# Attention units over both heads of a pair, DRAM casts of cache and w_out, a longer first K piece, and gate loads inside the projections

**Trace summary.** The page is one execution under the profiler, slowest core; times in us unless marked ns, Lnnn a source line. Parts: engine busy times, 40 slices in busy tenths (PEclk is TensorE's granted clock), DMA queues, the critical chain, the costliest instruction groups (busy, mean ns, idle before and its releaser), DMA issues.

```text
span 1215.0 us, 20635 instructions; the slowest of 8 cores (1202.4 to 1215.0 us)
## 1 busy us (share of the span) xinstructions
PE 1021.3 (84%) x6807; PEld 592.2 (49%) x6872; DVE 559.8 (46%) x915; ACT 457.1 (38%) x791; POOL 291.5 (24%) x305
## 2 busy tenths in 40 slices
PE   0459998999999898789999268889897797889996
PEld 0125444555554343345644146667675575644442
DVE  1237322565665601684166325555655454314343
ACT  2225332445453233442122125645555455521211
POOL 1114111222345611231033402423423322100000
PEclk9879999999999999899999669989999999899998
DMA  9777223233352399009800787899988977223332
GB/s 221 138 141 146 76 75 106 77 132 129 124 171 91 67 214 165 3 1 151 137 1 1 90 105 111 135 138 141 141 123 121 144 131 124 61 105 139 139 143 74
DMA packets 134950, 137.63 MB, mean 113 GB/s; under 512 B 42928, under 2 KB 122032, under 8 KB 129424
## 3 DMA queue, kind: packets, MB, share of 16 engines
q0 software_dynamic: 74320, 55.50, 34.9%
q1 hardware_dynamic: 60528, 80.82, 21.8%
HBM read 165.18 MB, written 26.54 MB: 158 GB/s over the span
## 4 chain that ended last, share of the span: by engine, by line
PE 62%; DMA 17%; DVE 7%; issue 7%; ACT 5%; POOL 1%; DVEq 0%; ACTq 0%; SPq 0%; POOLq 0%
PE ps L607 30%; PE ps L741 10%; PE ps L680 5%; DMA arena<-w_in 4%; PE ps L605 4%; PE ps L653 4%; DMA arena<-vscr 3%; PE ps L669 3%; DMA arena<-cv 3%; DMA v_own<-arena 2%; PE ps L591 1%; ACT arena L839 1%; DMA arena<-ck 1%; PE ps L617 1%; DMA arena<-b_s 1%
## 5 line engine op out<-in xcount | busy, mean ns | idle before, releaser
L607 PE MATMUL ps<-arena 128*128 128x512 bf16 (+1 forms) x2122 | 489.9, 385 | 64.9 <-DVE arena L900 32.5
L607 PEld LDWEIGHTS ps<-arena 128*128 128x128 bf16 (+1 forms) x2176 | 210.0, 99 | 311.9 <-issue 82.2
L1120 POOL TENSOR_TENSOR arena<-arena 128x512 f32<-128x512 f32 (+1 forms) x68 | 100.8, 1483 | 324.5 <-ACT arena L783 324.5
L680 PE MATMUL ps<-arena 128*128 128x344 bf16 (+1 forms) x768 | 151.2, 327 | 21.4 <-DMA arena<-w_in 13.3
L839 ACT ACTIVATE arena<-ps 128x512 bf16<-128x512 f32 x160 | 94.5, 593 | 158.0 <-PE ps L653 157.6
L921 DVE TENSOR_TENSOR arena<-arena 128x256 f32<-128x256 f32 (+1 forms) x68 | 68.1, 1001 | 150.2 <-ACT arena L783 149.0
L741 PE MATMUL ps<-arena 128*128 128x512 bf16 (+1 forms) x565 | 125.1, 382 | 5.3 <-DVE arena L1062 4.8
L1017 DVE TENSOR_TENSOR arena<-arena 128x512 bf16<-128x512 bf16 x160 | 76.7, 481 | 106.2 <-ACT arena L839 105.5
L653 PE MATMUL ps<-arena 128*128 128x64 bf16 (+2 forms) x592 | 104.7, 307 | 4.2 <-DVE arena L993 3.4
L680 PEld LDWEIGHTS ps<-arena 128*128 128x128 bf16 x768 | 80.5, 106 | 51.8 <-issue 24.3
L669 PE MATMUL ps<-arena 128*128 128x128 bf16 (+2 forms) x736 | 86.3, 264 | 21.9 <-DMA arena<-vscr 12.4
(11 more groups left out here) (108 smaller groups left out, 984.7 us busy)
## 6 DMA issues: line engine op xcount, KB each, us to landing
arena<-w_in POOLq DMA_DIRECT2D x10, 2048.0 KB, 25.2
arena<-x_halo SPq DMA_DIRECT2D x16, 1024.0 KB, 7.8
arena<-x_own SPq DMA_DIRECT2D x16, 1024.0 KB, 5.4
vscr<-arena SPq DMA_DIRECT2D x48, 192.0 KB, 2.3
arena<-w_in POOLq DMA_DIRECT2D x8, 1024.0 KB, 17.8
arena<-ck POOLq DMA_DIRECT2D x32, 256.0 KB, 8.9
arena<-cv POOLq DMA_DIRECT2D x32, 256.0 KB, 10.9
y_own<-arena SPq DMA_DIRECT2D x8, 1024.0 KB, 4.3
```

The source lines that it names most:

```text
L607: ins = E.matmul(out=nbank(k)[0:nt, :], lhsT=xnT[:, j, t0:t0 + nt], rhs=W[:, j, :], start=(j == 0), stop=(j == 15))
L680: ins = E.matmul(out=gbank(g), lhsT=WG[w % 3][:, j, cs:cs + 128], rhs=xnT[:, j, t0:t0 + nt], start=(j == 0), stop=(j == 15))
L1120: E.tensor_tensor(out=rt_.rearrange("p (h f) -> p h f", h=8)[0:nt], in0=raw_.rearrange("p (h f) -> p h f", h=8)[0:nt], in1=C, op=ALU.mult) ...
```

**Timings so far.**

| what | value |
|---|---|
| busy, share of the span: PE, DVE, ACT, POOL | 84%, 46%, 38%, 24% |
| granted clock, mean of a core | 0.945 to 0.950 |
| q0, the queue of GpSimd's casting DMAs | 74,320 packets, 55.50 MB written, 34.9% of 16 engines' span |
| q1, the other DMAs | 60,528 packets, 80.82 MB, 21.8% |
| a w_in piece of 2,048 KB, issue to landing, median | 25.2 us |
| chain of waits, 672 to 717 us | 35.74 us DMA of cv |
| PE's waits, 640 to 720 us | 13.3 us for w_in (gates), 12.2 us for ck |
| PE busy, 0 to 36, 36 to 66, 66 to 100 us | 1.87, 12.81, 25.42 us |

**Reference program.**

```python
z = rms_norm(x, norm_g) @ w_in                       # 2048 -> 7168
q, k, v, ga, u, vc, gb = split(z)                    # each 1024 wide
q, k = rope(q), rope(k)                              # 16 heads x 64
u, vc = gelu(u), layer_norm(gelu(vc), ln_g, ln_b)
# attention: three patterns (window, dilation) = (128,1), (512,4), (2048,16),
# merged by their softmax denominators; samples attend to cache_k, cache_v and the new rows
o_attn  = merge(softmax(mask(q @ k.T / 8)) @ v)
o_chunk = u * (tril(w_s) @ vc + b_s)                 # chunks of 128 positions
y = rms_norm(x + concat(o_attn * silu(ga), o_chunk * silu(gb)) @ w_out, final_g)
```

**Change tried.**

- A unit of attention takes both heads of a pair: 160 units still, 20 for each pair, a score matmul streaming both heads' queries (up to 512 columns) from one load of K. The accumulators of a pair fill four banks, so the gates have one bank; VectorE copies it to SBUF (GE) and multiplies later (GY). ScalarE and VectorE each copy one head's accumulators out. The transposes of cached K go in two halves of four, so a sample step has four parts.
- In the middle of the first stage GpSimd issues DMAs that cast half of cache_k and cache_v (the rows that are used) and all of w_out to bf16 in DRAM (PC); the later loads read these.
- The K and V pieces run over blocks 0 to 7 one piece after another; the pieces W2 and W3 are asked for later, and x from block 2 on waits for the first piece.
- The masks, gates and first cache blocks are asked for from within the first stage (PG).

```diff
-    out = [nat(n, 0) for n in range(4)] + [nat(n, 1) for n in range(4)]
-    out += [nat(n, p) for n in (4, 5) for p in (0, 1)]
-    out += [nat(n, 2) for n in range(6)]
-    out += [nat(n, p) for n in (6, 7) for p in (0, 1, 2)]
-    out += [nat(n, 3) for n in range(8)]
+    out = [nat(n, p) for p in range(4) for n in range(8)]
...
-        if k == 1:
+        if k == 6:
             ev.append(('W', 2))
-        if k == 5:
+        if k == 14:
             ev.append(('W', 3))
...
+        if FIRST_MID <= k < FIRST_MID + 48 and (k - FIRST_MID) % 5 == 0 and (k - FIRST_MID) // 5 < 8:
+            ev.append(('PC', (k - FIRST_MID) // 5))
+        if k == LAST_OF_P[7] + 4:
+            ev.append(('PG', 0))
+        if k == LAST_OF_P[8] + 1:
+            ev.append(('PG', 1))
+        if k == NT - 1:
+            ev.append(('PG', 2))
...
+        ss += [(it, 1), (it, 2), (it, 3), (it, 4)]
...
+        h, i = u // 20, u % 20
+        if h >= 1 and i == 0:
+            ev.append(('QZ', h))
         ev.append(('QK', u))
+        if made < len(late) and late[made][0] <= u:
+            ev.append(('GY', late[made][1]))
+            made += 1
...
+        if u >= 1 and u % 10 != 9 and pos < len(ss):
...
+    kscr = nc.dram_tensor("kscr", [4, 1024, 1024], BF16, kind="Internal").ap()
+    cvscr = nc.dram_tensor("cvscr", [4, 1024, 1024], BF16, kind="Internal").ap()
+    woscr = nc.dram_tensor("woscr", [D, D], BF16, kind="Internal").ap()
...
+    w_out_v = woscr.rearrange("(j p) c -> p j c", p=128)
...
-        XY = ps[:, 0:1024]
-        pkt = psb[:, 6 * 1024:7 * 1024].rearrange("p (m c) -> p m c", m=8)
+        XY = ps[:, 0:2048].rearrange("p (e t) -> p e t", e=2)
+        pkt = psb[:, 7 * 1024:7 * 1024 + 512].rearrange("p (m c) -> p m c", m=4)
...
+            return ps[:, (4 + u % 2) * 512:(5 + u % 2) * 512]
         def gbank(g):
-            return ps[:, (4 + g % 2) * 512:(4 + g % 2) * 512 + GTILES[g][3]]
+            return ps[:, 6 * 512:6 * 512 + GTILES[g][3]]
...
+            i = u % 20
+            if i < 4:
+                return [(sl(4 * i + s, 128, 16), sl(4 * i + s, 64, 16), 128 * s, 64) for s in range(4)]
+            if i == 4:
+                return [(slice(1920, 2048), slice(0, 128), 0, 128), (slice(2944, 3072), slice(896, 1024), 256, 128)]
+            if i < 12:
+                m = i - 5
+                return [(slice(2048 + 128 * m, 2176 + 128 * m), slice(128 * m, 128 * m + 256), 0, 256)]
+            r = i % 4
+            if i < 16:
+                return [(sl(2048 + r, 128, 4), sl(r, 256, 4), 0, 256)]
+            return [(sl(2560 + r, 128, 4), sl(512 + r, 128, 4), 0, 128), (sl(1536 + r, 128, 4), sl(r, 128, 4), 256, 128)]
+
+        def unit_values(u, e):
+
+            i = u % 20
+            if i < 4:
+                return [(4 * i + s, slice(128 * s + 64 * e, 128 * s + 64 * e + 64), sl((s % 2) * 512 + (4 * i + s) // 2, 64, 8)) for s in range(4)]
...
-                        ins = E.matmul(out=ps_unit(u)[:, c:c + nq], lhsT=KT[:, hp, kt], rhs=QZ[:, e, qs], start=True, stop=True)
+                        ins = E.matmul(out=ps_unit(u)[:, c:c + 2 * nq].rearrange("p (e q) -> p e q", e=2), lhsT=KT[:, hp, kt], rhs=QZ[:, :, qs], start=True, stop=True)
...
+                    for e in range(2):
+                        for n, (vt, pc, oc) in enumerate(unit_values(u, e)):
+                            ins = E.matmul(out=XY[:, e, oc], lhsT=Vt[:, vt, 64 * e:64 * e + 128], rhs=PTf[u % 3][:, pc], start=(u % 20 == 0 and n < 2), stop=False, skip_group_check=True)
...
-                        if g >= 2:
-                            E.wait_ge(s_gf, g - 1)
+                        if g >= 1:
+                            E.wait_ge(s_gx, g)
...
+                    if half:
+                        E.wait_ge(s_ktc, 2 * it + 1)
+                    elif it >= 1:
+                        E.wait_ge(s_sos, it)
+                    for m in range(4):
+                        ins = E.transpose(out=pkt[:, m, :], in_=Kc[qi % 2][:, 4 * half + m, 128 * sub:128 * sub + 128], identity=ident)
...
+                elif ev[0] == 'XC':
+                    hp = ev[1]
+                    E.wait_ge(s_pv, 20 * (hp + 1))
+                    if hp >= 1:
+                        E.wait_ge(s_fm, 4 * hp)
+                    E.activation(out=XYc[0], in_=XY[:, 0, :], func=AF.Copy).then_inc(s_xc, 1)
...
+                    E.activation(out=rD[0:64, :], in_=XYc[0][64:128, :], func=AF.Ln).then_inc(s_ln, 1)
+                    E.wait_ge(s_yc, hp + 1)
+                    E.activation(out=rD[64:128, :], in_=XYc[1][0:64, :], func=AF.Ln).then_inc(s_ln, 1)
+                    E.wait_ge(s_ln, 2 * hp + 2)
+                    E.activation(out=rD, in_=rD, func=AF.Exp, scale=-1.0).then_inc(s_rd, 1)
...
+                elif ev[0] == 'GE':
+                    g = ev[1]
+                    nt = GTILES[g][3]
+                    E.wait_ge(s_g, g + 1)
+                    if g >= 1:
+                        E.wait_ge(s_gf, g)
+                    E.tensor_copy(out=gc[:, 0:nt], in_=gbank(g)).then_inc(s_gx, 1)
...
+                elif ev[0] == 'GY':
+                    g = ev[1]
+                    nt = GTILES[g][3]
+                    E.wait_ge(s_gex, 3 * g + 3)
+                    if g >= 3:
+                        E.wait_ge(s_gm, g - 2)
+                    E.tensor_tensor(out=gy[g % 3][:, 0:nt], in0=gc[:, 0:nt], in1=gx[:, 0:nt], op=ALU.mult).then_inc(s_gf, 1)
...
+        def cast_cache(E, src, dst, b, sg):
+            E.dma_start(out=dst[b, 0:512, :].rearrange("(r i) c -> r i c", r=4), in_=src[b, 1536:2048, :].rearrange("(i r) c -> r i c", r=4)).then_inc(sg, 16)
+            E.dma_start(out=dst[b, 512:1024, :].rearrange("(r i) c -> r i c", r=4), in_=src[b].rearrange("(i r) c -> r i c", r=16)[0:4]).then_inc(sg, 16)
...
+            E.dma_start(out=dst[s], in_=src[b, :, cs].rearrange("(r i) c -> i r c", r=8)).then_inc(sg[s], 16)
...
+                elif ev[0] == 'PC':
+                    i = ev[1]
+                    if i < 4:
+                        cast_cache(E, ck, kscr, i, s_pck)
+                        cast_cache(E, cv, cvscr, i, s_pcv)
+                    else:
+                        rs = slice(512 * (i - 4), 512 * (i - 3))
+                        E.dma_start(out=woscr[rs, :], in_=w_out[rs, :]).then_inc(s_pcw, 16)
+                elif ev[0] == 'PG':
+                    if ev[1] == 0:
+                        E.wait_ge(s_mixd, 9)
+                        E.wait_ge(s_tm, len(MULS))
+                        E.dma_start(out=mtab.rearrange("p m f -> p (m f)"), in_=mtab_d).then_inc(s_mtin, 16)
+                        E.dma_start(out=masks.rearrange("p b m q -> p (b m q)"), in_=masks_d).then_inc(s_mkin, 16)
+                        E.wait_ge(s_nat, LAST_OF_P[7] + 1)
+                        for w in range(2):
+                            load_gate(E, w)
+                    elif ev[1] == 1:
+                        E.wait_ge(s_nat, LAST_OF_P[8] + 1)
+                        E.wait_ge(s_pck, 128)
+                        load_cache(E, 0, kscr, Kc, s_kc)
+                        E.wait_ge(s_pcv, 128)
+                        load_cache(E, 0, cvscr, Vc, s_vc)
+                        load_gate(E, 2)
+                    else:
+                        E.wait_ge(s_nat, NT)
+                        load_cache(E, 1, kscr, Kc, s_kc)
+                        load_cache(E, 1, cvscr, Vc, s_vc)
...
-            E.wait_ge(s_mixd, 9)
-            E.wait_ge(s_tm, len(MULS))
-            E.dma_start(out=mtab.rearrange("p m f -> p (m f)"), in_=mtab_d).then_inc(s_mtin, 16)
-            E.dma_start(out=masks.rearrange("p b m q -> p (b m q)"), in_=masks_d).then_inc(s_mkin, 16)
-            E.wait_ge(s_nat, LAST_OF_P[7] + 1)
-            for w in range(2):
-                load_gate(E, w)
-            E.wait_ge(s_nat, LAST_OF_P[8] + 1)
-            load_cache(E, 0, ck, Kc, s_kc)
-            load_cache(E, 0, cv, Vc, s_vc)
-            load_gate(E, 2)
-            E.wait_ge(s_nat, NT)
-            load_cache(E, 1, ck, Kc, s_kc)
-            load_cache(E, 1, cv, Vc, s_vc)
+            E.wait_ge(s_pcw, 64)
...
+                    if n == 2:
+                        E.wait_ge(s_win[SLOT[0]], 16)
...
```

More of the change, by code:

```diff
@@ L212, in order_a @@
             ev.append(('FIN', h - 1))
-        if late and late[0][0] <= u and not (h >= 1 and i in (1, 2)):
+        if late and made and not (h >= 1 and i in (1, 2)):
             ev.append(('GM', late.pop(0)[1]))
-        if h >= 2 and h % 2 == 0 and i == 4:
-            ev.append(('WO', h // 2 - 1))
-        if u % 6 != 5 and pos < len(ss):
+            made -= 1
+        if h >= 1 and i == 4:
+            ev.append(('WO', h - 1))
+        if u >= 1 and u % 10 != 9 and pos < len(ss):
             ev.append(('SS',) + ss[pos])
@@ L223, in order_a @@
             ev.append(('WO', 9))
-    ev += [('PV', 158), ('PV', 159), ('XC', 15)]
-    ev += [('GM', g) for (_, g) in late]
+    ev += [('PV', 158), ('PV', 159), ('XC', 7)]
```

(101 more changed lines are left out.)

143 lines of the change are left out of this document (52 added, 91 removed).

**Estimate beforehand.** The prediction took TensorE (PE) to bound all three stages, but for two holes. Its terms, -28 - 10 - 20 + 25 + 5 - 5 = -33, gave 1180 us, range 1140 to 1218.

**Effect.** Change in run time: +20.6%.

1477.31 us median of four runs (1464.52 to 1502.52) against 1213.78 (1210.36 to 1220.5): ratio 1.206, interval 1.1995 to 1.2125. Two of the four fell in a slower state in which one die shows a lower granted clock (1502.52 and 1489.58 us), so the ratio, the profile and all that follows go by the undisturbed runs, which took 1465 us. The change makes the kernel a fifth slower, 250 us by ratio. The forecast was 1180 us, 1140 to 1218.

A forecast was written before the change was run, and what follows sets the result against it.

The forecast's parts named there:

- should just fit, at 5 us lost: Projections: casts reading 50 MB, 190 us of all DMA engines, fit a stretch with DMA share 0.38, costing 5 us.
- The way to the other side: Slower case, about 1235 us, chance 0.11: casts fill GpSimd's queue, loads come 50 us late, gate bank costs 45.
- Asking for gates, masks and cache within the projections, 28 us: Start of attention: loads issued earlier, where DMA engines are idle, take back 28 of 35 us of PE idle time.
- Attention, a gain of 10 + 20 against a loss of 25: Attention: 10 us from halved cache bytes and 20 from fewer score loads, against 25 net for one gate bank.
- 20 us of PE less: Attention scores: K loaded once for both heads, 296 loads instead of 592 at 135 ns, saves about 20 us.
- The single gate bank: Attention: PE waits 1.0 to 1.5 us for VectorE at some 35 of 45 gate tiles; 25 us net.
- only takes the place of waits that PE has anyhow: Attention: part of the 35 to 50 us of gate-bank waits replaces existing PE waits, so 25 net is charged.
- 10 us: Attention: halving the bytes of cache loads ends most of the 12.4 us of waits for vscr, saving 10 us.
- The start, a gain of 5: Start of the kernel: the change there gives back 5 us.

**Why the prediction was wrong.**

**The main cause.** The changed kernel took 1465 us, 1.206 of the kernel before; without the casts of cache and w_out in DRAM it took 1304 us, 1.067 of it. The casts are 169 of the 250 us. The step that failed was that the casts "should just fit, at 5 us lost". The sum behind it, 50 MB read in some 190 us of all DMA engines, compared an amount with the free time of a whole stage. What counts is when they are asked for, and who asks: a burst of casts writes 4 MB and the next is due five tiles (about 18 us) later, but the first seven DMAs of 1 MB took from 223 to 314 us to land, and GpSimd stood 64 us in the issue of the eighth and 53 us in that of the fourteenth. GpSimd also makes one product of each rope, so the transposes of K and all of PE stood with it. With the same bytes asked for one DMA at a time, every fourth tile, and with w_out in shorter packets (which alone gave nothing clear of the noise, 1467 us), the kernel took 1358 us, 1.111 of the kernel before: about two thirds of the price, 115 us, is the bursts. Of the remaining 54 us up to 13 are a stand of GpSimd that is left ahead of the eighth cast; the rest shows in the waits as w_in pieces behind casts in the same queue (one wait of 25.9 us) and as stores that free ScalarE's buffers late, and was not taken apart further.

**The way to the other side** was named in the prediction (casts that fill GpSimd's queue, x, rope and w_in late) and priced at 50 us for a time of 1235; its own terms, -28 - 10 - 20 + 45 + 50 - 5, give 1245. The mechanism was right, the size was not: 169 us for the casts.

**Asking for gates, masks and cache within the projections, 28 us.** Right, mechanism and size: made alone on the kernel before it gave 1188 us against 1214, 27 us by ratio, and PE's waits for gate weights and cached K at the start of attention were gone.

**Attention, a gain of 10 + 20 against a loss of 25.** Wrong in sum and sign: with the early issue in both kernels, the one with units over both heads and one gate bank took 1275 us (ratio 1.048) and the one without them 1188 (0.978), a loss of 86 us. Term by term:

- "20 us of PE less" because K is loaded once for both heads did not come. The scores' matmuls are busy 103.9 us after, 104.7 before, with half the loads. Taken from the start of each unit's scores to the start of what follows, PE's idle time left out, all 160 units come to 77.2 us before and 77.3 in the kernel without casts and with the old start. The loads were not what bound them: a unit of the third pattern, whose queries lie 16 elements apart, takes 0.99 us for eight matmuls of 64 columns and 0.92 us for four of 128.

The start of a group of scores (L653 before, L680 in the kernel without casts and with the old start) and of the gate group behind it, in PE's timeline, gives the time that it takes. Before:

```profile
820.05 1.17 PE L653 MATMUL ps<-arena 128*128 128x64 bf16 x8
821.04 0.77 PE L680 MATMUL ps<-arena 128*128 128x344 bf16 x4
```

With both heads: third pattern (step 16), first pattern (step 1), second pattern (step 4):

```profile
789.43 1.10 PE L680 MATMUL ps<-arena 128*128 128x128 bf16 x4
790.35 0.93 PE L708 MATMUL ps<-arena 128*128 128x352 bf16 x5
...
814.20 0.38 PE L680 MATMUL ps<-arena 128*128 128x512 bf16 x1
814.41 0.89 PE L708 MATMUL ps<-arena 128*128 128x344 bf16 x5
815.59 0.61 PE L680 MATMUL ps<-arena 128*128 128x512 bf16 x1
816.03 0.77 PE L708 MATMUL ps<-arena 128*128 128x344 bf16 x4
```

All have 512 columns, and take 0.92, 0.21 and 0.44 us. The time goes by columns and their step, which the change does not alter. (The columns of K in the loads lie at the same steps; but half the loads in the same time speaks against them.)

- The single gate bank was charged 35 to 50 us gross, 25 net, and showed 61.8 us of waits (42 waits, 1.5 us on average; 7.8 before). But letting no gate tile begin in the unit in which the last one ended took 43 us of these waits away and gave only 12.6 us, since others came up at the sample step and the scores. What I counted as "only takes the place of waits that PE has anyhow" was the larger part.
- What I left out: the clock. PE's idle share in attention rose from 15% to 24%, the granted clock fell from 0.92 to 0.86, and by busy time times clock that is most of the 28 us of longer busy time. The other 54 us are idle time, and which part of the new loop is to blame for them (one lump of normalisation for a pair on ScalarE, the sample step in four parts, or VectorE's 23 us of extra work) was not taken apart. So the larger part of the 86 us has a place, the units over both heads, but no shown cause.
- "10 us" from halved cache loads: PE's wait for V rows read back from DRAM did vanish (12.4 us before, none after), but it is gone without the bf16 copies of the cache too, and attention took 451.7 us with them and 453.9 us without. Here the wait that vanished was worth nothing.

**The start, a gain of 5.** It costs some 23 us: the kernel without casts took 1304 us (ratio 1.067) with the new order of the first 32 tiles and 1275 (1.048) with the old. The eight blocks on end come out about 14 us apart, because every one has to be normalised, transposed and roped by VectorE and ScalarE while PE has one tile of 5.5 us for it. In the first 200 us PE waits 49.9 us for transposed x with the new order and 23.7 with the old, and between 60 and 130 us its granted clock is 0.75 against 0.88. The row for the new order:

```profile
PE ps L625 <- DVE arena L926: 49.9, 7, 7.7
```

The prediction gives no reason for its 5 us. What it passed over: with the old order PE has the four tiles of the second K piece to do after the fourth block, and then two tiles for each block that comes.

In sum, by ratio: -27 (early issue) + 86 (both heads, one gate bank) + 23 (start) + 169 (casts) = 251 us. Each part is the step from one kernel of a row to the next, so they must add up to the measured 250; it is no check of the single parts, which are known to about 6 us for the first two and 10 for the others.

**What to carry to other kernels.**

Before work is moved into a stage with idle DMA engines, compare the rate at which it is asked for with the rate at which the queue lands it, and ask what else the engine that issues it has to do: one that also computes hands every stall of its queue to the whole pipeline. Halving the weight loads saved nothing here, because the columns that stream through set the time; so look at the time of a whole group in the timeline before counting on fewer loads. And a wait on a buffer that is removed in a loop of several engines can come back at the next hand-over, as 26 of 43 us did here and more in smaller waits; look for an engine whose work got less before counting on it.

**What the runs showed of the hardware.**

- GpSimd can stand in the issue of a DMA, and in these runs that went by the running number of the cast, not by how many were under way. In all three kernels with casts in DRAM, and on all eight cores, the eighth cast went out 0.37 to 0.38 us after the sixth had landed; in the two with bursts the fourteenth went out 0.38 to 0.39 us after the twelfth had landed. On the profiled cores that made stands of 63.9 and 53.0 us in the changed kernel and of 64.2 and 55.5 with shorter w_out packets, with six casts under way when GpSimd stopped. With casts asked for one at a time the eighth stood 13.4 us with only two under way, and the twelfth had landed before the fourteenth was due. What it is that fills up after seven casts, and how large it is, no run here shows.
- A load that shares the DMA engines with the casts is slow whatever their packets: seven loads of 1 MB of x between 400 and 545 us took 25.1 us on average and 45.2 at most beside packets of 32 KB, 23.8 and 35.7 beside packets of 2 KB (over the eight cores the longest took 42 to 57 us and 30 to 39). The Trainium skill, DMA: Bandwidth & Descriptors, "Queues, rings and completion order", has each DMA engine take turns between queues packet by packet; the shorter longest load agrees with it, but the kernel's time hardly moved (1.206 and 1.199 of the kernel before).
- Moving columns that lie apart are slow: 0.41 ns a column at step 1, 0.86 at step 4 (8 bytes), 1.8 at step 16 (32 bytes), from 0.21, 0.44 and 0.92 us for 512 columns at the full clock. At a granted clock of 0.5 (1.2 GHz) only step 1 got slower: 0.41 us (median of 19 units), against 0.44 at step 4 (9 units) and 0.95 at step 16 (9 units), in the kernel without casts and with the old start. At the full clock the same medians are 0.22, 0.44 and 0.94 us, so the lower clock cost the matmuls with columns apart next to nothing. The Trainium skill, SBUF — State Buffer, "Door 1: The DMA port swizzle", states lines of 16 bytes with a penalty for each access that crosses to a new one, and strides that are free up to 8 bf16. The slow step 16 agrees; step 4, which by that note is free, took twice the time of step 1 here at the full clock, and the measurement decides.
